# Layer-0 input projection of a four-stage transformer kernel: twelve modulation blocks in place of fourteen, gate columns after its second weight slot

**Trace summary.** One profiled execution on the slowest core, in us unless ns is written; L12 is line 12 of the kernel. 1 busy time (PEld: TensorE's weight loads), 2 busy tenths in 40 slices (PEclk: granted clock), 3 DMA queues, 4 the chain that ended last, 5 costly groups with the idle time before them and its releaser, 6 DMA issues.

```text
span 2640.8 us, 24315 instructions
## 1 busy us (share of the span) xinstructions
PE 2151.9 (81%) x8004; PEld 1077.3 (41%) x8004; DVE 1346.1 (51%) x3198; ACT 838.2 (32%) x2229; POOL 611.4 (23%) x586
## 2 busy tenths in 40 slices
PE   5787998877799889799889787776899966666765
PEld 1554473323255346265456222222774632222221
DVE  2774657767565876556976577753104330111110
ACT  1213214444444844344834344432103310000000
POOL 1000014443433433433333444443000000000000
PEclk8897999999999999999999999999898977788888
DMA  8791458999999999999999999999431129999997
GB/s 320 285 371 75 170 214 348 422 421 420 421 385 421 404 404 417 421 405 421 361 406 404 421 421 421 422 421 374 141 141 61 46 83 418 429 428 429 428 428 317
DMA packets 105830, 907.53 MB, mean 344 GB/s; under 512 B 12246, under 2 KB 12532, under 8 KB 15412
## 3 DMA queue, kind: packets, MB, share of 16 engines
q0 software_dynamic: 77072, 550.75, 51.2%
q1 hardware_dynamic: 28644, 355.38, 32.4%
HBM read 904.98 MB, written 6.06 MB: 345 GB/s over the span
## 4 chain that ended last, share of the span: by engine, by line
PE 42%; DMA 37%; DVE 12%; ACT 6%; issue 2%; POOL 0%; SPq 0%; DVEq 0%; ACTq 0%; POOLq 0%
DMA arena<-in_peer_uv_dram,arena 20%; DMA arena<-in_moe_pieces_dram 14%; PE summed L1019 13%; PE gp L836 6%; PE gp L1083 4%; DVE y L2068 4%; PE gp L826 4%; DMA arena<-in_w_slots_dram 2%; PE gp L1079 2%; PE gp L1308 2%; PE turned L915 1%; DVE h L1883 1%; PE summed L927 1%; PE scores L902 1%; ACT arena L1542 1%
## 5 line engine op out<-in xcount | busy, mean ns | idle before, releaser
L1019 PE MATMUL summed<-arena 128*128 128x512 f32 x2048 | 1000.7, 622 | 213.2 <-ACT arena L1542 190.4
L2068 DVE CUSTOM_DVE_ANT_0 y<-arena,h 128x1024 f32<-128x1024 f32 x512 | 627.0, 1225 | 391.2 <-DMA arena<-in_peer_uv_dram,arena 341.5
L771 POOL DMA_INDIRECT arena<-in_peer_uv_dram,arena x512 | 569.1, 1112 | 915.1 <-PE summed L1019 825.5
L1019 PEld LDWEIGHTS summed<-arena 128*128 128x128 f32 x2048 | 366.9, 194 | 773.6 <-ACT arena L1542 428.8
L1536 ACT ACTIVATE arena<-arena 128x1 f32<-128x1 f32 x512 | 102.6, 200 | 508.4 <-DVE arena L2068 507.8
L1308 PE MATMUL gp<-arena,mod 128*32 128x512 f32 x1024 | 165.7, 783 | 116.5 <-DMA arena<-in_moe_pieces_dram 115.3
L1542 ACT ACTIVATE arena<-cst,arena 128x128 f32<-128x128 f32 x512 | 205.5, 401 | 16.8
L836 PE MATMUL gp<-hT,arena 128*128 128x256 f32 x896 | 200.4, 386 | 3.3 <-ACT hT L1426 1.4
L2356 DVE TENSOR_TENSOR mod<-mod,gp 128x512 f32<-128x512 f32 x8 | 5.5, 688 | 386.4 <-ACT mod L1733 386.4
L836 PEld LDWEIGHTS gp<-hT,arena 128*128 128x128 f32 x896 | 172.8, 194 | 31.8 <-issue 2.6
L1539 ACT ACTIVATE arena<-arena 128x1 f32<-128x1 f32 x512 | 150.7, 294 | 19.9 <-DVE arena L2057 3.3
(11 more groups left out here) (381 smaller groups left out, 2064.2 us busy)
## 6 DMA issues: line engine op xcount, KB each, us to landing
arena<-in_moe_pieces_dram SPq DMA_DIRECT2D x96, 2048.0 KB, 25.7
arena<-in_w_slots_dram SPq DMA_DIRECT2D x48, 2048.0 KB, 11.5
mod<-in_w_parts_dram SPq DMA_DIRECT2D x24, 1024.0 KB, 9.0
arena<-in_w_parts_dram SPq DMA_DIRECT2D x24, 1024.0 KB
arena<-in_peer_uv_dram,arena POOLq DMA_INDIRECT x512
t_rep<-t_rows POOLq DMA_DIRECT2D x1, 3066.0 KB, 14.1
arena<-t_rep POOLq DMA_DIRECT2D x1, 2304.0 KB, 19.2
na_rep<-na_rows POOLq DMA_DIRECT2D x1, 1778.0 KB, 7.5
```

The lines of the kernel that those rows point to most:

```text
L771: pool.indirect_dma_start(rowbuf[b], None, a["peer_uv"].rearrange("l n d -> (l n) d"), bass.IndirectOffsetOnAxis(ap=idx[:, col(n):col(n) + ...
L1019: mm = pe.matmul(op[:, b, :], diag[:, n % DIAGS, :], rowbuf[n % ROWS][:, D + b * 512:D + (b + 1) * 512], start=n % SLOTS == 0, stop=n % SL ...
L2068: v.tensor_tensor_reduce(y[:, t, :], rowbuf[n % ROWS][:, 0:D], h[:, t, :], 1.0, 0.0, ALU.mult, ALU.add, dots[:, c:c + 1]).then_inc(udot, 1)
```

**Old kernel.**

| what | value |
|---|---|
| time of the three runs | 2634.06, 2642.05, 2643.21 us |
| profiled execution | 2642.73 us, span 2640.8 us, granted clock 0.931 |
| busy in the span | TensorE 2151.9 us (81%), VectorE 1346.1 (51%), ScalarE 838.2 (32%), GpSimd 611.4 (23%) |
| chain that ended last | TensorE 42%, DMA 37%, VectorE 12%, ScalarE 6%, issue 2% |
| largest parts of that chain | gathers of retrieval rows (DMA) 20%, expert weights (DMA) 14%, sum of retrieved rows (TensorE) 13%, projections 10% |
| one table load of ScalarE | 1283 ns, mean of 53 |
| HBM rate in slices 6 to 22 of 40 | mostly 404 to 422 GB/s |

**Task.**

```python
def first_block(x, c, ada_w, ada_b, ...):
    c_act = silu(c)
    for layer in range(2):
        mod = c_act @ ada_w[layer] + ada_b[layer]
        sh1, sc1, g1, sh2, sc2, g2 = split(mod, 6)
        h = rms_norm(x, norm_mix_g[layer]) * (1 + sc1) + sh1
        y = mlstm_moba_mixer(h, ...) if layer == 0 else diff_attention_mixer(h, ...)
        x = x + g1 * y
        h = rms_norm(x, norm_ffn_g[layer]) * (1 + sc2) + sh2
        x = x + g2 * peer_ffn(h, peer_wq[layer], peer_keys[layer], peer_u[layer], peer_v[layer])
    return x

# layer 0, inside the mixer: projections by ev_w_in, a causal convolution of four taps
# and silu on q and k, and for the gates, in every chunk:
b = cumsum(log_sigmoid(f_pre))
```

**Patch.** The first two slots of `in0` have one modulation block ahead of each in the stream in place of two; the two blocks that this leaves over move to `out0` (four blocks in place of three) and `wq0` (four in place of three). The order of use by TensorE and ScalarE stays two blocks behind each `in0` slot, now for the first six slots; the last has none. TensorE transposes the gate columns after the second slot in place of the first. ScalarE does Exp and Ln of the gates after the first slot as before, and the second Exp and the copy of the columns (now `gates_out`) after the second. VectorE weighs the third block ahead of the wait for the logarithm, and it waits for the second Exp directly ahead of the first convolutions. The silu of the convolved channels now stands behind the copies of the modulation blocks.

```diff
--- before.py
+++ after.py
@@ -128,9 +128,9 @@
             slots.append(vecs.pop(0))
 
     w = ("ev_w_in", 0)
-    vec(2)
+    vec(1)
     cols("in0", w, 0, 0)
-    vec(2)
+    vec(1)
     cols("in0", w, 512, 4)
     vec(2)
     rows("in0", w, 1024, ("zn", 0))
@@ -145,11 +145,11 @@
     rows("out0", ("ev_w_out", 0), 0, ("y", 0))
     vec(1)
     rows("out0", ("ev_w_out", 0), CH, ("y", CH))
-    vec(2)
+    vec(3)
     for n in range(4):
         cols("wq0", ("peer_wq", 0), n * CH, 4 * n)
         if n < 3:
-            vec(1)
+            vec((1, 2, 1)[n])
     slots.append(("mem", view("w_mem_kv_2", 0, 0), [("cols", 0, 22), ("rows2", 256, ("zn", 1280))]))
     w = ("w_in_2", 0)
     cols("in2", w, 0, 0)
@@ -447,8 +447,8 @@
         vec_slots = phase_slots["vec"]
         in_order = list(phase_slots["ada"])
         for m, n in enumerate(phase_slots["in0"]):
-            in_order += [n] + vec_slots[2 * m:2 * m + 2]
-        in_order += phase_slots["out0"] + vec_slots[14:17] + phase_slots["wq0"] + vec_slots[17:20]
+            in_order += [n] + (vec_slots[2 * m:2 * m + 2] if m < 6 else [])
+        in_order += phase_slots["out0"] + vec_slots[12:16] + phase_slots["wq0"] + vec_slots[16:20]
         in_order += phase_slots["mem"] + phase_slots["in2"] + phase_slots["out2"]
         group_of, last_group, g_n = {}, {}, 0
         for n in in_order:
@@ -492,7 +492,7 @@
         CONVS = 6
         flat_h = h[:, :, :].rearrange("p t n -> p (t n)")
         flat_y = y[:, :, :].rearrange("p t n -> p (t n)")
-        weighed_w = [flat_h[:, CH * (i % 4):CH * (i % 4 + 1)] if i < 17 else flat_y[:, CH * (i - 17):CH * (i - 16)] for i in range(VECS)]
+        weighed_w = [flat_h[:, CH * (i % 4):CH * (i % 4 + 1)] if i < 16 else flat_y[:, CH * (i - 16):CH * (i - 15)] for i in range(VECS)]
         logits = {"moba": [work[:, CH * i:CH * (i + 1)] for i in range(4)],
                   "block2": [work[:, 0:3 * CH], flat_h[:, 0:3 * CH]]}
         turned_p = {"moba": [y[:, t, CH:2 * CH] for t in range(T)],
@@ -1191,9 +1191,10 @@
             gates()
             for m in range(7):
                 project("in0", slice(m, m + 1))
-                if m == 0:
+                if m == 1:
                     gate_columns()
-                project("vec", slice(2 * m, 2 * m + 2))
+                if m < 6:
+                    project("vec", slice(2 * m, 2 * m + 2))
             mlstm()
             head_sums("moba")
             pe.wait_ge(qk_done, len(QK["moba"]))
@@ -1202,8 +1203,8 @@
             hT_ready()
             pe.wait_ge(o_read, 4)
             project("out0")
-            project("vec", slice(14, 17))
-            pe.wait_ge(gemm_moved, group_end(vec_slots[16]))
+            project("vec", slice(12, 16))
+            pe.wait_ge(gemm_moved, group_end(vec_slots[15]))
             keep_clock("out0", 12)
             turn_h(1)
             hT_ready()
@@ -1212,7 +1213,7 @@
                 project("wq0", slice(m, m + 1))
                 pe.wait_ge(gemm_moved, group_of[phase_slots["wq0"][m]] + 2)
                 score_first(0, m)
-            project("vec", slice(17, 20))
+            project("vec", slice(16, 20))
             first_layer_rows()
             second_layer(0)
             second_layer(1)
@@ -1484,6 +1485,9 @@
                 act.wait_ge(gates_e, 1)
                 link(act.activation(E_, A_, ACT.Exp, scale=-1.0))
                 act.activation(E_, E_, ACT.Ln, bias=ones1[0:4, 0:1]).then_inc(gates_l, 1)
+
+            def gates_out():
+
                 act.wait_ge(gates_e, 2)
                 act.activation(EM_, EM_, ACT.Exp, scale=-1.0).then_inc(em_ready, 1)
                 act.wait_ge(gates_t, 1)
@@ -1675,16 +1679,19 @@
                 move("in0", slice(m, m + 1))
                 if m == 0:
                     gates_rest()
+                if m == 1:
+                    gates_out()
+                if m < 6:
+                    move("vec", slice(2 * m, 2 * m + 2))
                 if m in (1, 2):
                     for c in range(4 * m - 4, 4 * m):
                         silu(c)
-                move("vec", slice(2 * m, 2 * m + 2))
             mlstm()
             head_norms("moba")
             move_turned(1)
             attention("moba")
             move("out0")
-            move("vec", slice(14, 17))
+            move("vec", slice(12, 16))
             norm(1)
             move_turned()
             act.wait_ge(lam_s, 1)
@@ -1693,7 +1700,7 @@
             for m in range(RING):
                 move("wq0", slice(m, m + 1))
                 move_scores(0, 0, 2 * m)
-            move("vec", slice(17, 20))
+            move("vec", slice(16, 20))
             exp_scores(0)
             exp_scores(1)
             first_layer_rows()
@@ -1873,7 +1880,7 @@
                 _, l, m = slots[n][2][0]
                 w = ring[:, n % RING, :].rearrange("p (k c) -> p k c", k=KT)
                 acc = weighed_w[i]
-                if 4 <= i < 17:
+                if 4 <= i < 16:
                     v.wait_ge(gemm_done, group_end(vec_slots[i - 4]))
                 v.wait_ge(w_landed[n % RING], 16 * (n // RING + 1))
                 link(v.tensor_scalar(acc, w[:, 0, :], cact[:, 0:1], None, ALU.mult))
@@ -1907,6 +1914,7 @@
                 v.wait_ge(gates_f, 1)
                 v.scalar_tensor_tensor(out=A_, in0=F_, scalar=-1.0, in1=F_, op0=ALU.mult, op1=ALU.max).then_inc(gates_e, 1)
                 weigh(1)
+                weigh(2)
                 v.wait_ge(gates_l, 1)
                 link(v.scalar_tensor_tensor(out=A_, in0=F_, scalar=0.0, in1=E_, op0=ALU.min, op1=ALU.subtract))
                 link(v.tensor_tensor_scan(B_, ONE_, A_, 0.0, ALU.mult, ALU.add))
@@ -1916,7 +1924,6 @@
                 link(v.tensor_scalar(NM_, NM_, -1.0, None, ALU.mult))
                 v.wait_ge(em_ready, 1)
                 v.sem_inc(gates_g, 1)
-                weigh(2)
                 v.wait_ge(gemm_moved, group_end(phase_slots["in0"][0]))
                 for c in range(4):
                     convolve(c)
@@ -1925,14 +1932,14 @@
                 v.wait_ge(gemm_moved, group_end(phase_slots["in0"][1]))
                 for c in range(4, 8):
                     convolve(c)
-                for i in range(5, 14):
+                for i in range(5, 12):
                     weigh(i)
 
             def mlstm():
 
                 v.wait_ge(gates_c, 1)
                 v.wait_ge(bias_w, 48)
-                v.wait_ge(gemm_done, group_end(vec_slots[13]))
+                v.wait_ge(gemm_done, group_end(vec_slots[11]))
 
                 def log_weights(hh):
 
@@ -2220,10 +2227,10 @@
             head_norms("moba")
             attention("moba")
             v.sem_inc(y_ready, 1)
-            for i in range(14, 17):
+            for i in range(12, 16):
                 weigh(i)
             residual(modrow(2), "out0", T)
-            v.wait_ge(gemm_done, group_end(vec_slots[16]))
+            v.wait_ge(gemm_done, group_end(vec_slots[15]))
             norm(1, x, modrow(4), modrow(3))
             v.wait_ge(lam_in, 32)
             for c in range(2):
@@ -2234,7 +2241,7 @@
             link(v.tensor_tensor(small[:, 44:45], small[:, 43:44], small[:, 42:43], ALU.subtract))
             link(v.tensor_scalar(small[:, 44:45], small[:, 44:45], -LAM_INIT, None, ALU.add))
             link(v.tensor_scalar(onorm, onorm, 1.0 - LAM_INIT, None, ALU.mult))
-            for i in range(17, VECS):
+            for i in range(16, VECS):
                 weigh(i)
             for u in range(2):
                 for stage in range(7):
```

**Forecast.** No engine was taken as full: TensorE waits for blocks VectorE weighs and for late slots. Output projection 6.7 us plus input projection 1, about 8 us, gave 2650 us, range 2640 to 2661; within 0.5% 0.64, slower 0.30, faster 0.06.

**After the run.** Run time went up by 0.62%.

Over 20 runs each the changed kernel took 2649.98 us (median) against 2634.47 us, 15.5 us more. The ratio over the runs, which is not that of the two medians, is 1.0062 with a 95% interval of 1.0049 to 1.0076, that is 16.3 us, between 12.9 and 20.0. One run of the changed kernel was a slow one (5311.99 us); the ratio leaves it out, and it moves the median by 0.2 us. The kernel before lies 7.6 us lower over 20 runs than over the three runs shown above. The profiled execution of the changed kernel had a span of 2654.4 us, 13.6 more than before.

The account below looks back on a forecast made before the run.

Parts of the forecast that it names:

- The step on the late Exp: Input projection: second Exp, behind ScalarE's copies of the second slot, ends near 104.4 us; VectorE waits 14 us before first convolutions.
- The term of the input projection: Input projection up to the mLSTM: mLSTM starts at 209 to 211 us, a change of 0 to +2 us.
- The block in the output projection: End of the output projection: a fourth block adds one weighing, +6.7 us, and the norm and query projection move with it.
- The block in the query projection: Query projection: the extra block should mostly fit into VectorE's waits; no time added in the sum.
- The sum of the prediction: Whole kernel: 6.7 us for the output projection plus 1 for the input projection, about 8 us slower.
- The strongest way to the other side: Input projection: later Exp costs little, two freed weighings end it 13.4 us earlier; less 6.7 us, kernel about 2635 us.
- freed weighings: Input projection: VectorE weighs two blocks fewer, 6.7 us each, which frees 13.4 us.

**Why the prediction was right, and where its sum was wrong.**

**The main cause.** The change makes the kernel 15.5 us slower (12.9 to 20.0 by the ratio of the runs), and all of that arises ahead of the first dot product of the retrieval stage. By the means over the traces of the kernel before and of the changed kernel, each in full and cut off behind that dot product (for the first two stages also over that with one sum moved forward), the input projection takes 144.3 us in place of 138.7 (+5.6), the output projection up to the residual 35.5 in place of 28.6 (+6.9), and the query projection up to the first dot product 70.7 in place of 67.5 (+3.2): 15.7 us. The last two come with the two moved modulation blocks. The first is one wait of VectorE for the late second Exp, ahead of its first convolutions: with this wait taken from VectorE, and the kernel cut off behind the first dot product, the program took 409.95 us in place of 421.44, and its input projection 133.6 us in place of 144.8. With the gates left in their old order and the blocks moved, the input projection took 140.5 us (two traces), so against that order the late Exp costs about 4 us.

**The step on the late Exp was right.** The prediction read that ScalarE would end the second Exp only behind the copies of the second slot, at about 104.4 us, and that VectorE would stand still for 14 us ahead of its convolutions. The Exp ran from 105.2 to 105.6 and VectorE, whose gate work ended at 92.9 in place of 90.2, waited 12.90 us. The prediction let the third slot start at 119.7; it started at 121.8. The table load took 1.28 us and the Exp began 0.01 us after it. The Trainium skill, "ScalarE: Activation LUTs", section "What ACT_TABLE_LOAD costs", states 1283 ns for the load, which agrees, and about 1380 ns more for a drain at each switch; behind ScalarE's last copy the load began within 0.02 us, so no such drain shows here and the measured 1.3 us decide.

**The term of the input projection was sized too low.** Predicted was 0 to +2 us up to the mLSTM, which was to start at 209 to 211; the full trace shows +2.4, the mean over the traces +5.6. The prediction had reckoned 22 us from the end of a slot until the next but one can start (load, two weighings, sum) and 14 us for a slot; from 119.7 these give 205.7 for the mLSTM, so the 209 to 211 did not follow from them. In the trace of the changed kernel the 22 us were 22.9 (137.1 ends the third slot, 160.0 starts the fifth) and 23.2 and 23.4 in the next two, and four slots that followed a wait took 15.5 to 15.6 us in place of 14.0. The kernel before had two long slots (15.75 and 15.64 us), and the matmuls of all seven took 104.2 us in place of its 102.0. The clock goes with the longer slots: from 106 to 120 us TensorE was busy for 1.28 us, and the granted clock was 0.57, near the lower of its two levels (1.2 GHz); over the next 13 us, all of them busy, it was 0.81, and after that 1.00 (2.4 GHz):

```profile
106.00:120.00 14.00, 1.28 (x7) 0.46 (x5) 13.29 (x26) 0.78 (x2) 0.00 (x0) 0.57 0.62 264
120.00:133.00 13.00, 13.00 (x25) 5.72 (x26) 12.32 (x24) 3.82 (x7) 0.00 (x0) 0.81 0.42 161
133.00:141.00 8.00, 5.52 (x13) 2.21 (x13) 7.15 (x11) 1.20 (x2) 0.00 (x0) 1.00 0.33 111
```

(Busy time in stretches of the changed kernel; the columns are PE, PEld, DVE, ACT and POOL, then granted clock, DMA share and GB/s.) By the Trainium skill, "TensorE: Matmul & The Clock Gate", section "What's actually happening", "the default state is throttled, and activity releases the throttle"; the three stretches agree with that.

**The block in the output projection was right.** Predicted +6.7 us, measured +7.1 in the full trace: the weighing that ended the stage is followed by another. With one block moved back into the input projection the stage took 28.9 us again.

**The block in the query projection was the step that failed.** The prediction let it vanish in VectorE's waits. Its weighing did: VectorE had finished its top-k work at 400.4 us, ahead of the first dot product. But TensorE sums the blocks at the end of the query projection, and the first dot product waits for the last sum. With four sums there, 7.7 us passed from the last score matmuls to the first dot product in place of 4.1; with one of the four summed two slots earlier, 4.05. One stage was looked at for the engine that weighs, not for the one that sums. The sum itself is the smaller part: in one of the six traces with four sums (blocks moved, gates in their old order, cut off) 4.8 us passed and the stage took 67.4 us, as before. In the other five the copy of the scores, which ScalarE makes ahead of its copies of the sums, came 2.2 to 2.5 us late; why it does is not shown.

**The time was met for a wrong reason.** The sum of the prediction was 7.7 us, called 8, half of the measured 15.5. It was put on top of 2642.05 us, the median of three runs, and 20 runs gave 2634.47, which is 7.6 us less. The two errors cancel to within a microsecond, and that is luck: the predicted 2650 says nothing for the sum. By the stages above 8.0 us were missing in it: 4.6 in the input projection (5.6 in place of 1), 3.2 in the query projection (in place of nothing) and 0.2 in the output projection.

**The strongest way to the other side** was that the Exp costs little and the projection then ends 13.4 us earlier. The first part did not happen. With VectorE's wait taken away, only 5 us of those 13.4 appear (133.6 us for the input projection in place of 138.7): each of the later pairs of blocks still waits for a buffer that a slot of the projection releases. Even so that program took 10.1 us more, cut off, than the kernel before cut off, 7.0 of them ahead of the first dot product: the moved blocks cost more than the freed weighings bring.

**The halves do not add up.** The new order of the gates alone cost 14.2 us and the moved blocks alone 13.1, both together 15.5 (all by medians). With all blocks in their old places the late fourth block holds back its buffer, which the third slot needs, and the input projection takes 10 us more (151.7 and 145.9 in place of 138.7); with two blocks moved, the third slot needs another buffer, but the cost of the two blocks comes in.

**What stays open.** With one block back in the input projection the trace shows the output projection 7 us shorter, and the time came out only 1.1 us lower, with an interval of about 5 us to either side; whether the block costs that much in the input projection was not settled. The moved blocks alone lost 13.1 us in the full runs and about 10.7 at the first dot product of the program cut off; that is within the intervals. The kernel with VectorE's wait taken away was timed only cut off, so what the moved wait brings in the full kernel was not measured.

**What to carry to other kernels.**

When work is moved to a stage that seems to have room, look there for every engine that handles it, the one that sums and copies as well as the one that computes: what stands last in the stage is on the path. When an instruction is moved behind other long work, list who waits for it; a wait that serves a third engine belongs on that engine (here 11.5 us for one moved wait, in the kernel cut off behind the first dot product). Where single runs of a kernel spread by 16 us, three runs are no base for a time, so judge a forecast by its difference.

**What the runs showed of the hardware.**

ScalarE's copy of the last scores started 1.2 us after the last score matmuls had started in the five traces with three sums behind them, and 3.4 to 3.7 us after it in five of the six traces with four sums (the profile names "remote" as what ended the wait). Nothing in the traces says what it waited for, and no run here settles it. It makes up most of the 3.7 us by which the first dot product comes later behind the last score matmuls.

The stage from the mLSTM to the output projection took between 63.2 and 70.2 us with the same instructions. The granted clock there was 0.81 in the two traces of 63.2 and 63.6 us, 0.75 in the changed kernel (67.4 us) and 0.71 in the trace of 70.2 us. So this stage alone moves a single trace by up to 7 us, which is part of why single traces put the first dot product so differently.
